# Dilated attention in residue order, with softmax sums exchanged between two token orders

**Trace summary.** One profiled execution on the slowest core, in us unless ns is written; L12 is line 12 of the kernel. 1 busy time (PEld: TensorE's weight loads), 2 busy tenths in 40 slices (PEclk: granted clock), 3 DMA queues, 4 the chain that ended last, 5 costly groups with the idle time before them and its releaser, 6 DMA issues.

```text
span 1329.0 us, 16344 instructions
## 1 busy us (share of the span) xinstructions
PE 1305.9 (98%) x6227; PEld 1080.3 (81%) x6227; DVE 756.2 (57%) x1045; ACT 524.8 (39%) x743; POOL 33.1 (2%) x31
## 2 busy tenths in 40 slices
PE   7999999999999999999999999999999999999998
PEld 7788888888888777788888888888888878878877
DVE  6754545444448675654444444444768488885554
ACT  6443223233334554432232322333333354665334
POOL 0510000000000000000000000000000000020000
PEclk9999999999999999999999999999999999999999
DMA  5332222223332112223232222333534121112211
GB/s 189 96 126 95 95 95 95 79 87 95 99 100 76 58 33 64 71 94 120 81 108 94 95 79 77 97 96 107 162 90 152 45 64 48 49 64 95 96 64 64
DMA packets 120888, 119.43 MB, mean 90 GB/s; under 512 B 13500, under 2 KB 117896, under 8 KB 120584
## 3 DMA queue, kind: packets, MB, share of 16 engines
q1 hardware_dynamic: 120784, 118.76, 28.3%
q10 hardware_dynamic: 56, 0.01, 0.0%
HBM read 114.57 MB, written 4.19 MB: 89 GB/s over the span
## 4 chain that ended last, share of the span: by engine, by line
PE 89%; DVE 6%; ACT 2%; issue 1%; DMA 0%; DVEq 0%; SPq 0%; ACTq 0%
PE psum L1887 27%; PE psum L1889 26%; PE psum L1888 26%; PE psum L2071 1%; PE psum L2094 1%; PE psum L2256 1%; PE psum L2228 1%; PE psum L2388 1%; PE psum L2242 1%; ACT w_hi L655 1%; DVE w_lo L1166 1%; PE psum L2081 1%; PE psum L1925 1%; DVE du L1505 0%; PE psum L2342 0%
## 5 line engine op out<-in xcount | busy, mean ns | idle before, releaser
L1887 PE MATMUL psum<-xg_hi,w_hi 128*128 128x512 f32 x1088 | 432.3, 397 | 1.2 <-DVE emb L1745 0.8
L1889 PE MATMUL psum<-xg_hi,w_lo 128*128 128x512 f32 x1088 | 423.9, 390 | 0.0
L1888 PE MATMUL psum<-xg_lo,w_hi 128*128 128x512 f32 x1088 | 423.8, 389 | 0.0
L1887 PEld LDWEIGHTS psum<-xg_hi,w_hi 128*128 128x128 f32 x1088 | 204.7, 188 | 44.3 <-issue 1.5
L1889 PEld LDWEIGHTS psum<-xg_hi,w_lo 128*128 128x128 f32 x1088 | 204.2, 188 | 43.2
L1888 PEld LDWEIGHTS psum<-xg_lo,w_hi 128*128 128x128 f32 x1088 | 204.5, 188 | 40.7 <-issue 1.2
L1300 DVE TENSOR_TENSOR w_lo<-w_raw,w_hi 128x2048 fp32r<-128x2048 f32 x40 | 91.8, 2294 | 145.6 <-ACT w_hi L748 145.6
L1327 DVE TENSOR_TENSOR w_lo<-w_raw,w_hi 128x2048 fp32r<-128x2048 f32 x32 | 73.3, 2292 | 115.6 <-ACT w_hi L774 115.6
L1887 PE MATMUL psum<-act_hi,w_hi 128*128 128x512 f32 x352 | 137.2, 390 | 0.0
L1888 PE MATMUL psum<-act_lo,w_hi 128*128 128x512 f32 x352 | 137.0, 389 | 0.0
L1889 PE MATMUL psum<-act_hi,w_lo 128*128 128x512 f32 x352 | 136.9, 389 | 0.0
(11 more groups left out here) (361 smaller groups left out, 1624.1 us busy)
## 6 DMA issues: line engine op xcount, KB each, us to landing
w_raw<-in_ffn_w_gate SPq DMA_DIRECT2D x22, 1024.0 KB, 5.1
w_raw<-in_ffn_w_up SPq DMA_DIRECT2D x22, 1024.0 KB, 5.2
w_raw<-in_w_in SPq DMA_DIRECT2D x16, 1024.0 KB, 5.5
w_raw<-in_ffn_w_down SPq DMA_DIRECT2D x16, 768.0 KB, 4.8
w_raw<-in_ffn_w_down SPq DMA_DIRECT2D x16, 640.0 KB, 4.5
w_raw<-in_mla_w_o SPq DMA_DIRECT2D x4, 1024.0 KB, 5.0
w_raw<-in_w_out SPq DMA_DIRECT2D x4, 1024.0 KB, 4.9
w_raw<-in_w_ple_gate SPq DMA_DIRECT2D x4, 1024.0 KB, 4.9
```

Of the source, the lines that this page charges most:

```text
L1887: pe.matmul(o, wh, xh, start=start, stop=False, skip_group_check=True)
L1888: pe.matmul(o, wh, xl, start=False, stop=False, skip_group_check=True)
L1889: return pe.matmul(o, wl, xh, start=False, stop=stop, skip_group_check=True)
```

**Old kernel.**

| | before |
|---|---|
| time, median of 3 runs | 1330.7 us (1330.65 to 1330.87) |
| the profiled execution | 1330.81 us, its span 1329.0 us |
| TensorE matmul (PE) busy | 1305.9 us, 98% |
| weight load (PEld) busy | 1080.3 us, 81% |
| VectorE (DVE) busy | 756.2 us, 57% |
| ScalarE (ACT) busy | 524.8 us, 39% |
| chain that ended last | PE 89%, DVE 6%, ACT 2% |
| granted TensorE clock | 0.999 of full speed |

**Computes.**

```
DIL_PAIRS = ((128, 1), (512, 4), (2048, 16))
...
    s = jnp.einsum("bdhnqe,bdhnke->bdhnqk", qs, kc) * (E ** -0.5)
...
    mask = (dist[None] >= 0) & (dist[None] <= steps) & (j >= 0)
    p, m, den = _masked_softmax(s, mask)
    o = jnp.einsum("bdhnqk,bdhnke->bdhnqe", p.astype(v.dtype), vc)
    lse = (m + jnp.log(den))[..., 0]
...
    alpha = jax.nn.softmax(jnp.stack(lses, axis=0), axis=0)
    y = jnp.concatenate([alpha[gi][..., None].astype(outs[gi].dtype) * outs[gi]
                         for gi in range(len(DIL_PAIRS))], axis=2)
```

**Change tried.** Queries, keys, values and gates of groups 1 and 2 are written in residue order: token t goes to block t mod 4 of 128. A query of group 1 or 2 then sees only keys of its own block, under two masks; group 0 stays in natural order, with its own block and the one before. So a head has 7 + 8 blocks instead of 27 (f is 0 for group 0 and 1 for the other two). A token's sums now lie in different rows for the two orders. `spread` puts the maxima and sums of each order on 16 columns, `cross` carries them by four matmuls with 0/1 matrices (`pick`) to the rows of the other order, and `factors` makes each row's factor from its own and the other's numbers. Groups 1 and 2 are put back into natural order by the gate's access pattern. The order of work on all engines in the stage is rewritten; the second half of a pair of embedding pieces gets bank 2, and the output projection takes features 6, 7, 5 last. Removed lines of the orders of work are left out below; the functions before show them.

```diff
-        DSTEP = ((0, 3), (0, 0), (0, 2), (0, 1), (1, 2), (1, 1), (1, 0), (1, 3))
-        D_FIRST = (0, 3 * T, 0, 2 * T, 0, 2 * T, 0, T)
-
-        D_BLOCKS = {3: [(1, k) for k in range(4)] + [(2, k) for k in range(4)] + [(0, 2), (0, 3)],
-                    2: [(1, 0), (1, 1), (1, 2), (0, 1), (2, 0), (2, 1), (2, 2), (0, 2)],
-                    1: [(1, 0), (1, 1), (2, 0), (2, 1), (0, 0), (0, 1)],
-                    0: [(1, 0), (2, 0), (0, 0)]}
+        DSTEP = ((0, 0), (0, 1), (1, 1), (1, 0))
+        D_BANKS = ((1, 2), (3, 0), (1, 2), (0, 3))
+        D_BLOCKS = (((2, 0, 1), (2, 0, 2), (3, 0, 2), (3, 0, 3), (1, 0, 0), (1, 0, 1), (0, 0, 0)),
+                    tuple((r, g, r) for r in range(NB) for g in (1, 2)))
+        D_ROWS = (((2, 0, 0, 2), (3, 0, 2, 2), (1, 1, 0, 2), (0, 1, 2, 1)),
+                  tuple((r, r // 2, r % 2 * 2, 2) for r in range(NB)))
         HALF = [slice(e * T // 2, (e + 1) * T // 2) for e in range(2)]
         HALF_BANKS = (3, 4)
         FIN_BANKS = ((5, 6, 7, 0), (1, 2, 3, 5))
-        Y_ORDER = (2, 3, 4, 0, 1, 5, 6, 7)
-
-        def d_rows(i):
-
-            return {3: squares[:, 0, :], 0: squares[:, 1, :], 2: sq_sum2[:, :], 1: root[:, :]}[i][:, 0:3 * P].rearrange("p (g d) -> p g d", d=P)
+        Y_ORDER = (2, 3, 4, 0, 1, 6, 7, 5)
...
+        def permuted(x):
+
+            return x.rearrange("p (r a i) -> p i a r", r=4, i=4)
+
+        def natural(x):
+
+            return x.rearrange("p (i a r) -> p i a r", i=4, r=4)
...
+                    j, f = DSTEP[x]
+                    act.wait_ge(*((sem("n_turned"), len(NSTEP) - 2), (sem("n_turned"), len(NSTEP)), (sem("p_turned"), 2), (sem("d_turned"), 2))[x])
+                    for n, (y, b, k, w) in enumerate(D_ROWS[f]):
+                        if n % 2 == 0:
+                            act.wait_ge(sem("d_max"), 2 * x + 1 + n // 2)
+                        act.activation(d_probs(x)[:, b * T + k * P:b * T + (k + w) * P], bank[D_BANKS[x][b]][:, k * P:(k + w) * P], ACT.Exp,
+                                       bias=d_stat[j][:, 0, f, y:y + 1], accum_out=d_stat[j][:, 1, f, y:y + 1]).then_inc(sem("d_exp"), 1)
...
+                def ratio(j):
+
+                    act.wait_ge(*at(f"bounded{j}"))
+                    act.activation(d_total, d_gap, ACT.Exp).then_inc(*mark(f"ratio{j}"))
...
                 keys_hi(1, 1)
                 turned_hi(46)
+                softmax_exp(0)
                 features_hi(0)
                 turned_hi(47)
+                keys_hi(1, 2)
                 features_hi(1)
+                dilated_query(5)
+                softmax_exp(1)
                 sparse_half(5)
                 turned(0)
+                keys_hi(1, 0)
                 softmax_exp(2)
+                ratio(0)
                 turned(1)
+                split_hi(n_out)
                 softmax_exp(3)
                 act.wait_ge(sem("n_sum"), 6)
                 y_hi(2)
+                turned(2)
+                ratio(1)
                 y_hi(3)
+                turned(3)
                 y_hi(4)
...
+                        if KINDS[t][0] == "d" and (t - W_MAIN) % 3:
+                            dve.tensor_tensor(permuted(u_dst(t)), natural(u_bank(t)), natural(sq_sum2[:, :]), ALU.mult).then_inc(sem("u_free"), 1)
...
+                def spread(j):
+
+                    x = 2 * j + 1
+                    dve.wait_ge(sem("d_exp"), 4 * x + 4)
+                    if j == 0:
+                        dve.wait_ge(*at("lane_mask"))
+                    else:
+                        dve.wait_ge(*at("crossed0"))
+                    lanes = bass.AP(lane.tensor, lane.offset, [list(lane.ap[0]), [0, NB], [0, 2], [1, 4]])
+                    for f in range(2):
+                        stats = d_stat[j][:, :, 1 - f, :]
+                        wide = bass.AP(stats.tensor, stats.offset, [list(stats.ap[0]), [1, NB], [8, 2], [0, 4]])
+                        to = d_spread.rearrange("p (x f k y) -> p x f k y", x=4, f=2, k=2)[:, :, f, :, :]
+                        last = dve.tensor_tensor(to, wide, lanes, ALU.mult)
+                    last.then_inc(*mark(f"spread{j}"))
+
+                def factors(j):
+
+                    there = d_cross(j).rearrange("p (f k y) -> p k f y", f=2, k=2)
+                    gap, total, factor = (x.rearrange("p (f y) -> p f y", f=2) for x in (d_gap, d_total, d_factor[j]))
+                    dve.wait_ge(*at(f"crossed{j}"))
+                    dve.tensor_tensor(gap, d_stat[j][:, 0, :, :], there[:, 0, :, :], ALU.subtract).then_inc(*mark(f"apart{j}"))
+                    dve.wait_ge(*at(f"apart{j}"))
+                    dve.tensor_scalar(d_gap, d_gap, 80.0, None, ALU.min).then_inc(*mark(f"bounded{j}"))
+                    dve.wait_ge(*at(f"ratio{j}"))
+                    dve.tensor_tensor(total, total, there[:, 1, :, :], ALU.mult).then_inc(*mark(f"weighed{j}"))
+                    dve.wait_ge(*at(f"weighed{j}"))
+                    dve.tensor_tensor(total, total, d_stat[j][:, 1, :, :], ALU.add).then_inc(*mark(f"totalled{j}"))
+                    dve.wait_ge(*at(f"totalled{j}"))
+                    dve.reciprocal(d_factor[j], d_total).then_inc(*mark(f"factors{j}"))
 
                 def rows(x):
-                    j, i = DSTEP[x]
+                    j, f = DSTEP[x]
                     dve.wait_ge(sem("d_pv"), x + 1)
-                    dve.wait_ge(sem("d_inv"), x + 1)
-                    dve.tensor_scalar(d_rows(i)[:, :, 64 * j:64 * j + 64], d_out(x).rearrange("p (g d) -> p g d", d=64),
-                                      row_inv[:, x % 8:x % 8 + 1], None, ALU.mult).then_inc(sem("d_rows"), 1)
+                    dve.wait_ge(*at(f"factors{j}"))
+                    c = slice(64 * j, 64 * j + 64)
+                    factor = d_factor[j][:, 4 * f:4 * f + 4]
+                    if f == 0:
+                        dve.tensor_tensor(d_rows(0).rearrange("p (i d) -> p i d", i=4)[:, :, c], d_out(x).rearrange("p (i d) -> p i d", i=4),
+                                          factor.rearrange("p (i d) -> p i d", d=1).to_broadcast([P, 4, 64]), ALU.mult).then_inc(sem("d_rows"), 1)
+                    else:
+                        dve.tensor_tensor(squares[:, :, :].rearrange("p g (r d) -> p r g d", r=4)[:, :, :, c], d_out(x).rearrange("p (r g d) -> p r g d", r=4, g=2),
+                                          factor.rearrange("p (r g d) -> p r g d", g=1, d=1).to_broadcast([P, 4, 2, 64]), ALU.mult).then_inc(sem("d_rows"), 1)
...
                 dilated_max(0)
                 turned_lo(46)
+                split_lo(FIRST["ple_proj"], 0)
                 features_lo(0)
                 turned_lo(47)
                 dilated_max(1)
                 features_lo(1)
+                dilated_query_lo(5)
                 split_lo(FIRST["ple_proj"], 1)
                 split_lo(FIRST["ple_proj"], 2)
                 sparse_sum(5)
+                spread(0)
                 dilated_max(2)
                 embedding(0)
+                factors(0)
                 rows(0)
+                embedding(1)
                 dilated_max(3)
                 rows(1)
                 embedding(2)
+                split_lo(n_out)
+                y_lo(2)
+                spread(1)
+                embedding(3)
+                factors(1)
                 rows(2)
+                y_lo(3)
+                embedding(4)
+                embedding(5)
+                y_lo(4)
                 rows(3)
                 embedding(6)
                 embedding(7)
                 y_lo(0)
                 y_lo(1)
+                gate(0, 1)
+                gate(1, 2)
+                gate(2, 0)
                 split_lo(n_out + 1)
+                for f in (6, 7, 5):
...
+                pe.wait_ge(sem("dq_lo"), (1, 5, 6, 2)[x])
+                pe.wait_ge(*((sem("dk_lo"), 2), (sem("dk_lo"), 6), (sem("dk1_lo"), 4), (sem("dk1_lo"), 6))[x])
+                for b in range(2):
+                    o = bank[D_BANKS[x][b]]
+                    for y, c in ((y, k) for y, bb, k, w in D_ROWS[f] if bb == b):
+                        for n, (g, kb, w) in enumerate(((0, max(y - 1, 0), min(y + 1, 2)),) if f == 0 else ((1, y, 1), (2, y, 1))):
+                            for part, k in enumerate(d_keys(j, g)):
+                                pe.matmul(o[:, (c + n) * P:(c + n + w) * P], q_st[:, 2 * g + j, y * P:(y + 1) * P], k[:, kb * P:(kb + w) * P],
+                                          start=part == 0 and c + n == 0, stop=False, skip_group_check=True)
+                    rows = dmask[:, 2 * f:2 * f + 2, :].rearrange("p m c -> p (m c)")
+                    for h in range(2):
+                        if f == 0 and b == 1 and h == 1:
+                            mm = pe.matmul(o[:, 2 * P:3 * P], ident_r[:, :], rows[:, P:2 * P], start=False, stop=True, skip_group_check=True)
+                        else:
```

(191 more changed lines are left out.)

119 lines of the change are left out of this document (34 added, 85 removed).

**Estimate beforehand.** TensorE was taken to set the pace; its work falls from 27.7 to 19.0 us, 8.7 us less, with new waits roughly offset by present gaps, giving 1322 us, between 1318.5 and 1327 us.

**After the run.** The kernel needs nearly the same time, 0.31% less.

The changed kernel takes 1326.08 us (median of 7 runs, 1324.25 to 1330.6) against 1330.7 us before (1330.65 to 1331.26). The ratio is 0.9969, with a 95% interval of 0.996 to 0.9978: 4.6 us faster between the medians, 2.9 to 5.3 by the interval, where 8.7 were forecast. Its runs differ by over 6 us, those of the kernel before by 0.6. The profiled execution took 1324.35 us, one of the three fastest; its span is 1322.3 us, 6.7 us less than before.

The account below looks back on a forecast made before the run.

Parts of the forecast that it names:

- value products: TensorE, dilated stage: two matmuls per block at 0.11 us, 11.8 us before and 6.5 us after.
- The transposes: TensorE, dilated stage: one per block every 0.11 us, 5.9 us before and 3.3 us after.
- all terms of the new kernel: TensorE after the change: transposes 3.3 us, value products 6.5, scores with masks about 7.4, exchange matmuls 1.8.
- Scores with masks: TensorE: 1.13 us for six blocks, 1.80 for ten; about 10 us for 54 blocks, about 7.4 us afterwards.
- the new waits: TensorE waits about 2 us at the second exchange and 1 us near the returned rows, roughly the present gaps' worth.
- the present gaps: TensorE's gaps before the change, in two of the dilated stage's 10 us slices: 2.4 us and 1.0 us.
- The first scores: Start of the stage: it may start sooner, because these need only the keys of one group; no size given.
- strongest way to slower: Each of the exchange's two TensorE waits and two at the end cost 3 to 4 us: about 1334 us; slower 0.04.

**Why the prediction was right in direction and wrong in size.**

**The main cause of the outcome.** The kernel became faster because TensorE, which sets the pace of the stage, has 9.9 us less to do: scores, transposes and value products of 54 blocks took 29.0 us, those of 30 blocks with the exchange 19.1. That work counts in full is shown from the other side: issuing the 60 value-product matmuls a second time, 6.5 us of work, made the kernel 8 us slower, of which 1.7 us were a longer time at half clock. It became only 4.6 us faster at the median because waits took back 1.9 us and TensorE's clock, which fell to half rate in the middle of the stage, at least another 1.7: the profiled execution, with one such fall, was 6.7 us faster in its span, and the median one ran 1.7 us longer at a lower mean clock (0.997 against 0.998). In a second series the same kernel gained 6.4 us (1324.41 against 1330.81), with fewer of the longer times.

**The work, mis-sized in the safe direction.** The forecast had 27.7 us before and 19.0 after. The transposes (5.9 against 6.2), value products (11.8 against 11.4) and all terms of the new kernel came out within 0.4 us. Scores with masks were 11.4 us and not 10: the price per block came from two steps (0.18 and 0.19 us), and the other two, with several short runs, cost 0.20 to 0.21 and 0.30. Over all terms the work fell by 9.9 us and not 8.7. This error of 1.2 us hid part of the two that follow, which was luck. That the median still lies inside the stated range, near its slow end, is luck too: nothing in the working would have put it there.

**The waits, the first step that failed.** The forecast took the new waits, about 3 us, to be worth roughly the present gaps, of which it counted 2.4 and 1.0 us; a third slice, 1190 to 1200 us, had 0.4 more. So it let the waits cancel. The waits foreseen came: 1.3 us at the second exchange (forecast about 2), behind a weight split of 2.3 us and an output split on VectorE; 0.9 us at a weight split behind the returned rows (forecast 1 us near them). What failed was the start. The first scores did come 0.6 us sooner (1181.61 against 1182.20 us), but the second head's scores were moved from the fifth step to the third, and with them came a new wait of 2.1 us for the low parts of that head's keys, which GpSimd makes: its pair of operations ended at 1191.41 us and the scores began at 1191.57. In all, 3.8 us of waits became 5.7: 1.9 us of the gain, where the forecast had nothing.

**The clock, a term that the forecast put at nothing.** It priced all of TensorE's work at the full-speed pace. In the kernel before, the granted clock of the stage is 1.00 throughout. In the changed one it fell from 2.4 to 1.2 GHz at about 1211.3 us, for 3.4 us, 2.8 us after the end of the wait at the exchange and with TensorE busy. Three experiments bound what this costs. With the small products that feed the second exchange moved ahead of the weight split, that wait was gone and so was that fall, but the clock fell for 6.8 us behind the early wait instead, and the kernel took 1324.3 us. With ScalarE's high parts of the second head's keys written earlier as well, idle time was no less (4.50 against 4.37 us), but in the profiled run of 1321.02 us the clock stayed up; the median was 1321.67 us, with a mean clock of 0.997 against 0.999, so a shorter loss remained in some runs. With the keys early alone, one execution had 17.2 us at half rate and took 1330.2 us, another took 1323.16. The Trainium skill, "TensorE: Matmul & The Clock Gate", in its section "Terms", puts the penalty at the time at the lower level times one minus the ratio of the two rates, here one half; the traces agree: 3.4 us of span for 6.8 us at half rate.

**The far side.** The forecast's strongest way to slower was that each of two exchange waits and two at the end cost 3 to 4 us. The first exchange has no wait in the profile and the second 1.3 us. The exchange still is the dear part of the change: without it (each row's factor from its own sums only) the kernel took 1319.08 us, 7.0 us less than with it (5.3 against the second series), and only 1.8 of these are its matmuls.

**What stays open.** The same early wait of 2.1 us was followed by a fall in the kernel with the small products moved ahead and by none in the profiles of the changed kernel and of the one without the exchange. The kernel before has a wait of 1.5 us at the start of the stage, longer than the exchange's 1.3, and its clock stays at full speed; so the length of one wait does not decide it. Why an execution has a fall and another of the same kernel a longer one or two, and why the first series of runs had more of them than the second, no run here settles. The Trainium skill, in the same page's section "What's actually happening", says that what watches the activity does not restart with the kernel. That would let one program meet it at different points; no run here shows it.

**What to carry to other kernels.**

Count TensorE's issues first: in a stage where it has no slack, the 6.5 us of 60 more matmuls came out in full. Then give a new wait of 1 to 2 us in that stage a chance of costing more than its length, because the clock may fall behind it and take another 1.7 to 5 us. Moving a small dependent exchange ahead of long operations in the in-order queue that feeds it takes away its wait, but look at the clock before counting that as gain: alone it brought 1324.3 us, hardly less than the 1324.41 of the second series without it, and together with the earlier keys 1321.67. Where a change brings a later step forward, list everything that this step reads, with the engine that makes it, and do not trust the one name that a profile gives for a wait on several semaphores.

**What was not expected of the hardware.**

A TensorE that is 98% busy over the kernel ran at half clock near the end of it, for 3.4, 6.8 and 10.3 us at a time, 1 to 3 us behind waits of only 1.3 to 2.1 us, and so the executions of the kernel with the keys early lie between 1323.16 and 1330.2 us. A matmul with 16 moving columns issues no faster than one with 64: 0.85 us for 8 exchange issues, 0.11 us each, as for the value products.
